# Prompt logits in pairs on row halves, a split first load, and four products moved to DVE

**Profiler page.** The page is one execution under the profiler, slowest core; times in us unless marked ns, Lnnn a source line. Parts: engine busy times, 40 slices in busy tenths (PEclk is TensorE's granted clock), DMA queues, the critical chain, the costliest instruction groups (busy, mean ns, idle before and its releaser), DMA issues.

```text
span 1772.8 us, 28029 instructions
## 1 busy us (share of the span) xinstructions
PE 1758.3 (99%) x9914; PEld 1722.3 (97%) x9914; DVE 1075.5 (61%) x1906; ACT 707.1 (40%) x1131; POOL 295.1 (17%) x420
## 2 busy tenths in 40 slices
PE   9999999999999999999999999999999999999998
PEld 8989999999999999999999999999999889999998
DVE  7897755544588755554476665554447877555533
ACT  5365433333377433333222333333323564333331
POOL 5253200001216400001100210000131444000011
PEclk9999999999999999999999999999999999999999
DMA  8312333333333433334334333333355113433441
GB/s 296 112 60 73 118 118 118 118 131 131 119 119 97 143 121 121 123 113 140 131 119 130 113 127 118 118 118 128 124 158 199 62 61 107 136 125 118 130 142 60
DMA packets 63846, 216.97 MB, mean 122 GB/s; under 512 B 7153, under 2 KB 8769, under 8 KB 63521
## 3 DMA queue, kind: packets, MB, share of 16 engines
q1 hardware_dynamic: 59520, 202.25, 34.8%
q0 software_dynamic: 3280, 12.12, 2.3%
q10 hardware_dynamic: 976, 1.70, 0.3%
HBM read 212.38 MB, written 3.66 MB: 122 GB/s over the span
## 4 chain that ended last, share of the span: by engine, by line
PE 95%; DVE 2%; issue 1%; ACT 1%; DMA 0%; POOL 0%; DVEq 0%; ACTq 0%; POOLq 0%
PE bank L789 29%; PE bank L788 28%; PE bank L787 28%; PE bank L967 1%; PE bank L948 1%; PE bank L950 1%; PE bank L949 1%; PE bank L1012 1%; PE bank L991 1%; DVE w_lo L1406 1%; PE bank L973 0%; PE bank L890 0%; PE bank L1018 0%; DMA x<-in_x_t 0%; PE bank L1026 0%
## 5 line engine op out<-in xcount | busy, mean ns | idle before, releaser
L1406 DVE TENSOR_TENSOR w_lo<-raw,w_hi 128x1024 fp32r<-128x1024 f32 x382 | 490.3, 1288 | 306.9 <-ACT w_hi L1126 305.3
L787 PE MATMUL bank<-a_hi,w_hi 128*128 128x400 f32 (+2 forms) x1936 | 673.3, 348 | 1.1 <-DVE w_lo L1406 1.1
L788 PE MATMUL bank<-a_lo,w_hi 128*128 128x400 f32 (+2 forms) x1936 | 665.8, 344 | 0.0
L789 PE MATMUL bank<-a_hi,w_lo 128*128 128x400 f32 (+2 forms) x1936 | 665.4, 344 | 0.0
L1126 ACT ACTIVATE w_hi<-raw 128x1024 fp32r<-128x1024 f32 x382 | 400.0, 1052 | 345.9 <-PE bank L789 337.9
L787 PEld LDWEIGHTS bank<-a_hi,w_hi 128*128 128x128 f32 (+1 forms) x1936 | 362.5, 187 | 5.3 <-issue 1.2
L789 PEld LDWEIGHTS bank<-a_hi,w_lo 128*128 128x128 f32 (+1 forms) x1936 | 364.9, 188 | 0.7
L788 PEld LDWEIGHTS bank<-a_lo,w_hi 128*128 128x128 f32 (+1 forms) x1936 | 362.7, 187 | 2.6
L789 PE MATMUL bank<-h_hi,w_lo 128*128 128x400 f32 (+1 forms) x704 | 240.8, 342 | 0.0
L788 PE MATMUL bank<-h_lo,w_hi 128*128 128x400 f32 (+1 forms) x704 | 240.1, 341 | 0.0
L787 PE MATMUL bank<-h_hi,w_hi 128*128 128x400 f32 (+1 forms) x704 | 239.2, 340 | 0.0
(11 more groups left out here) (262 smaller groups left out, 1795.3 us busy)
## 6 DMA issues: line engine op xcount, KB each, us to landing
raw<-in_w_all SPq DMA_DIRECT2D x382, 512.0 KB, 3.4
bias_p<-rel_scratch POOLq DMA_DIRECT2D x2, 2176.0 KB, 11.2
k_s<-in_ck_t POOLq DMA_DIRECT2D x4, 512.0 KB, 8.3
v_c<-in_cv POOLq DMA_DIRECT2D x2, 1024.0 KB, 15.2
ki_s<-in_cki_t POOLq DMA_DIRECT2D x4, 256.0 KB, 5.3
x<-in_x_t SPq DMA_DIRECT2D x2, 400.0 KB, 6.4
x<-in_x_t ACTq DMA_DIRECT2D x2, 400.0 KB, 6.9
out_v_t<-v_f POOLq DMA_DIRECT2D x2, 400.0 KB, 4.7
```

Of the source, the lines that this page charges most:

```text
L787: pe.matmul(out, wh, hi[:, kc, c0:T], start=(first and n == 0), stop=False)
L788: pe.matmul(out, wh, lo[:, kc, c0:T], start=False, stop=False)
L789: mm = pe.matmul(out, wl, hi[:, kc, c0:T], start=False, stop=(last and n == len(blocks) - 1))
L1406: nc.vector.tensor_tensor(w_lo[:, s, :], raw[:, s, :], w_hi[:, s, :].bitcast(F32), ALU.subtract).then_inc(lo_ready, 1)
```

**Timings so far.**

| | before |
|---|---|
| median of 3 runs | 1774.59 us (1774.51 to 1774.62) |
| the profiled execution's own time | 1774.61 us |
| its span in the profile | 1772.8 us |
| granted TensorE clock, mean | 0.999 of full speed |
| PE busy | 1758.3 us (99%) |
| DVE / ACT / POOL busy | 1075.5 (61%) / 707.1 (40%) / 295.1 us (17%) |
| chain that ended last | PE 95%, DVE 2%, issue 1%, ACT 1%; L967 1.1% |
| DVE busy from 79 to 100 us (layer 0's first logits) | 18.57 of 21.00 us |
| DVE busy from 140 to 160 us | 14.87 of 20.00 us |
| PE busy from 79 to 100 us | 20.18 of 21.00 us |

**Computes.**

```python
for l in range(DEPTH):                       # D_MODEL 1024, 16 heads of 64, 4 key heads
    xn = rmsnorm(x, norm_mix[l])
    ...
    x = x + out
    x = x + swiglu(rmsnorm(x, norm_ffn[l]), f_wg[l], f_wu[l], f_wd[l])

# attention: the logits, before bias, mask of the selected keys and softmax
logits = jnp.einsum('qgrd,qkgd->qgrk', qg, kg).astype(jnp.float32) * HEAD_DIM ** -0.5
...
# recurrent block: its end
_, h = lax.associative_scan(lru_combine, (a, u), axis=1)
out = (h.astype(xn.dtype) * y_branch) @ w_out + b_out      # y_branch = gelu(xn @ w_y + b_y)
```

**Modification.**

1. `prompt_pair` issues the prompt logits of both key heads of one query row together: each is a product over 64 rows, on rows 0 to 63 and on rows 64 to 127, into the two logit banks. It waits until both banks are free. 2. At the start the first two token chunks load alone, the first weight unit is split in two halves of 512 columns, parameters go on the SP queue, and 17 products of ones replace 24. 3. In the recurrent block the first four products with the gelu branch are DVE's, ahead of a regrouped ACT and DVE order, and the gate's blocks wait for one bank at a time.

```diff
-WARM_UP, TAIL_BUSY = 24, 5
+WARM_UP, TAIL_BUSY = 17, 5
@@ sync
+            sp.dma_start(par[:], params).then_inc(in_par, 16)
             load(None, 0, 0)
@@ gpsimd, recurrent
+                    pool.wait_ge(yh_ready, 4)
                     pool.tensor_tensor(y_b[:, m, :], y_b[:, m, :], qq[:, m, :], ALU.mult).then_inc(yh_ready, 1)
...
-                    for m in range(0 if what is merge else 4, CH):
+                    for m in range(4, CH):
@@ tensor
+                    if i is None and u == 0 and b == 4:
+                        pe.wait_ge(lo_ready, 1)
...
+                def free_logits(n):
                     if n < 2:
                         pe.wait_ge(evacuated, t0 + 12 + n)
                     else:
                         pe.wait_ge(lg_ready, IB[a] + n - 1)
+                    return logit_bank(a, n)
+                def prompt_pair(n):
+                    _, gp, (t, gi, r) = ITEMS[a][n]
+                    keys = width(ITEMS[a][n])
+                    pe.wait_ge(evacuated, t0 + 9 + 4 * gp + r + 1)
+                    both = [free_logits(n), free_logits(n + 1)]
+                    for half in range(2):
+                        rows = slice(64 * half, 64 * half + 64)
+                        pe.matmul(both[half][:, 0:keys], q_t[rows, 4 * gp + r, 128 * t:128 * t + 128], kz[rows, half, gp, 0:keys],
+                                  start=True, stop=True).then_inc(lg_done, 1)
...
-                        mm = pe.matmul(ps, q_t[:, 4 * gp + r, 128 * t:128 * t + 128], kz[:, gi, gp, 0:keys], start=True, stop=True)
+                        if what[1] == 0:
+                            prompt_pair(n)
+                        return
@@ tensor, recurrent
-                            pe.wait_ge(gate_out, 4 * m)
+                                pe.wait_ge(gate_out, 4 * m - 3 + g)
@@ scalar
-            act.dma_start(par[:], params).then_inc(in_par, 16)
-            for n in (0, 2):
-                act.dma_start(x[:, 2 * n:2 * n + 2, :], x_t[:, 2 * n:2 * n + 2, :]).then_inc(in_x[n], 16)
+            act.dma_start(x[:, 0, :], x_t[:, 0, :]).then_inc(in_x[0], 16)
+            act.dma_start(x[:, 1, :], x_t[:, 1, :]).then_inc(in_second, 16)
+            act.dma_start(x[:, 4:6, :], x_t[:, 4:6, :]).then_inc(in_x[2], 16)
...
-                          [(gelu, m) for m in range(4)], [(gelu, 4), (merged_high, 0), (merged_high, 1)],
-                          [(merged_high, 2), (merged_high, 3), (gelu, 5)], [(gelu, 6)], [(gelu, 7), (merged_high, 4)],
+                          [(gelu, m) for m in range(4)], [(merged_high, m) for m in range(4)] + [(gelu, 4)],
+                          [(gelu, 5)], [(gelu, 6)], [(gelu, 7), (merged_high, 4)],
...
-            split(None, 0, 0)
-            for m in range(CH):
+            act.wait_ge(in_x[0], 16)
+            normed(None, 0, None, a_hi, P_NMIX)
+            act.wait_ge(raw_in[0], 16)
+            nc.scalar.activation(w_hi[:, 0, 0:512], raw[:, 0, 0:512], ACT.Copy).then_inc(first_hi, 1)
+            act.wait_ge(in_second, 16)
+            normed(None, 1, None, a_hi, P_NMIX)
+            nc.scalar.activation(w_hi[:, 0, 512:1024], raw[:, 0, 512:1024], ACT.Copy).then_inc(hi_ready, 1)
+            for m in range(2, CH):
@@ vector
+                def merge(m):
+                    dve.wait_ge(tail, 3 * m + (5, 3)[m % 2])
+                    dve.wait_ge(gelu_ready, m + 1)
+                    nc.vector.tensor_tensor(y_b[:, m, :], y_b[:, m, :], qq[:, m, :], ALU.mult).then_inc(yh_ready, 1)
...
-                          [], [(merged_low, 0), (merged_low, 1)], [(merged_low, 2), (merged_low, 3), (recur, 4)],
+                          [(merge, m) for m in range(4)], [(merged_low, m) for m in range(4)], [(recur, 4)],
```

More of the change, by code:

```diff
@@ L423, in program @@
         pv_done = sem("pv_done")
+        first_hi, first_lo, in_second = sem("first_hi"), sem("first_lo"), sem("in_second")
         few_ready, v_spread, rinv_ready = sem("few_ready"), sem("v_spread"), sem("rinv_ready")
@@ L777, in unit @@
                 s = u % RING
-                pe.wait_ge(lo_ready, aff(i, k, u + 1))
+                if i is None and u == 0:
+                    pe.wait_ge(first_lo, 1)
+                else:
+                    pe.wait_ge(lo_ready, aff(i, k, u + 1))
                 hi, lo = rhs
@@ L954, in dense @@
                         mm.then_inc(half_done, 1)
-                def logits(n):
-                    kind, gp, what = ITEMS[a][n]
-                    keys = width(ITEMS[a][n])
+                def free_logits(n):
                     if n < 2:
@@ L962, in logits @@
                         pe.wait_ge(lg_ready, IB[a] + n - 1)
-                    ps = logit_bank(a, n)[:, 0:keys]
-                    if kind == "prompt":
-                        t, gi, r = what
-                        pe.wait_ge(evacuated, t0 + 9 + 4 * gp + r + 1)
-                        mm = pe.matmul(ps, q_t[:, 4 * gp + r, 128 * t:128 * t + 128], kz[:, gi, gp, 0:keys], start=True, stop=True)
-                    elif kind == "sample":
+                    return logit_bank(a, n)
[8 more added lines that the diff above has]
+                                  start=True, stop=True).then_inc(lg_done, 1)
+                def logits(n):
+                    kind, gp, what = ITEMS[a][n]
+                    keys = width(ITEMS[a][n])
+                    if kind == "prompt":
+                        if what[1] == 0:
+                            prompt_pair(n)
+                        return
+                    ps = free_logits(n)[:, 0:keys]
+                    if kind == "sample":
                         b = what
@@ L1056, in recurrent @@
                         pe.wait_ge(xc_fed, 2 * m + 2)
-                        if m:
-                            pe.wait_ge(gate_out, 4 * m)
-                        else:
+                        if not m:
                             pe.wait_ge(rstd_ready, 2 * l + 1)
                         for g in range(4):
+                            if m:
+                                pe.wait_ge(gate_out, 4 * m - 3 + g)
                             unit(None, u0 + k, 0, [(2 * g, 2 * m), (2 * g + 1, 2 * m + 1)], (b_hi, b_lo), 0, bank[4 + g],
@@ L1901, in _ @@
             dve.wait_ge(in_par, 16)
-            split(None, 0, 0)
-            for m in range(CH):
+            dve.wait_ge(in_x[0], 16)
+            normed(0, a_hi, a_lo, P_NMIX)
+            dve.wait_ge(first_hi, 1)
+            nc.vector.tensor_tensor(w_lo[:, 0, 0:512], raw[:, 0, 0:512], w_hi[:, 0, 0:512].bitcast(F32), ALU.subtract).then_inc(first_lo, 1)
+            dve.wait_ge(in_second, 16)
+            normed(1, a_hi, a_lo, P_NMIX)
+            dve.wait_ge(hi_ready, 1)
+            nc.vector.tensor_tensor(w_lo[:, 0, 512:1024], raw[:, 0, 512:1024], w_hi[:, 0, 512:1024].bitcast(F32),
+                                    ALU.subtract).then_inc(lo_ready, 1)
+            for m in range(2, CH):
                 if m % 2 == 0:
```

**Estimate beforehand.** TensorE was taken to bound the kernel, busy for 1758.3 of 1772.8 us. Pairs 2.5 us, start about 1 us and recurrent block 1.3 us were summed to 4.8 us gained, so 1769.8 us, range 1764.5 to 1774.0 us.

**Outcome.** About level: a run takes 0.32% more time than it did.

The changed kernel takes 1780.14 us (median of 8 runs, 1780.03 to 1780.65) against 1774.56 us before on the same chip: a ratio of 1.0032, 95% interval 1.0022 to 1.0041. It is slower by 5.6 us. The profiled execution took 1780.06 us, its span is 1778.3 us, 5.5 us more than the span before.

A forecast was written before the change was run, and what follows sets the result against it.

The forecast's parts named there:

- the pairs: Prompt logit products issued in pairs on row halves: counted as 2.5 us gained, after change-over losses and slightly longer DVE waits.
- grow a little: TensorE's waits on DVE, 1.4 us before, grow slightly because a pair waits for both banks; no separate size given.
- Three instruction times to a pair instead of four: Prompt logit pairs: overlap shortens each pair by one instruction, saving about 5.5 us over 16 pairs of each width.
- the reading: Four column-half products (L1012) took 1.01 us; read as one half's second instruction running beside the other's first.
- The change-over: Full-array product after column-half work took 0.65 instead of 0.46 us; part paid at 32 pairs loses 2 to 3 us.
- The way to the other side: Each of 32 pairs pays 0.2 us on entry and exit, 12.8 us, giving about 1779.5 us; over 0.2% slower: chance 0.10.
- The start: Kernel start: a single token chunk lands near 5.3 instead of 7.36 us, ACT gets two weight halves; about 1 us gained.
- The recurrent block: TensorE waits 1.5 us there for products' lower parts; with DVE making the first four products, 1.3 us comes back.

**Why the prediction was wrong.**

The forecast was 1769.8 us, faster by 4.8 us; measured were 1780.14 us, slower by 5.6 us. The main cause of the measured outcome is the wait that pairing brings: the first product of a pair may not start until both logit banks are free. In a kernel without pairs and without half rows, that one stricter wait alone raised the time from 1771.54 to 1780.73 us, and with it TensorE's waits on the reduction with which DVE empties a logit bank from 1.4 to 8.7 us. With the prompt logits alone put back, the changed kernel took those 1771.54 us: the pairs, counted as 2.5 us gained, cost 8.6 us.

- **The failed step: that the waits on DVE, 1.4 us before, "grow a little".** They grew to 10.2 us, and the first pairs' wait for the copy of the queries out of their second bank grew from 0.8 to 2.5 us. The forecast saw DVE busy for 18.57 of 21.00 us and took the remaining slack for a small cost. But the kernel before ran well because the two banks let a product wait for the reduction of two steps earlier, so that DVE could be a whole step late. The pair waits for the reduction of the last step; DVE's normalising, selection rounds and weight splits lie between a pair's two reductions, TensorE stands until they are done, and then DVE stands until the next pair gives it a product. From 79 to 100 us TensorE fell from 20.18 to 17.54 us busy and DVE from 18.57 to 17.05 us. The order on DVE shares in it: with the selection rounds and weight splits moved behind the second reduction, the same work took 1777.22 us.

- **Three instruction times to a pair instead of four: the size came out, the order did not.** The forecast let the second instruction of one product run beside the first of the other, 3 x 0.23 = 0.69 us for 272 keys; measured were 0.66 us. But the trace of the changed kernel has the first instructions of a pair's two products start 6 or 7 ns apart, in all 32 pairs. They run side by side from the start, and a pair lasts no longer than a half-row product issued alone (0.65 us). The column halves that the reading came from did the same before the change: the eight instructions at 1448.93 us start in twos, 5 to 7 ns apart. So only two instruction times are left, and what fills the rest is the change-over, the time that going from full-array to half-row products and back takes: 0.2 us at a pair's entry (0.66 against 0.46 us, 0.45 against 0.25 us) and 0.2 us in the dense product behind it (0.37 against 0.17 us). That the sum fits is luck. The Trainium skill, TensorE: Matmul & The Clock Gate, section "Why this matters for your kernels", has small products in separate row groups run concurrently, with starts within 4 ns. The trace agrees that they do, here with 6 or 7 ns and for plain fp32 products of two instructions each.

- **The change-over: under-sized.** 2 to 3 us were taken off for 32 pairs. With the pieces above a 272-key pair and the dense product behind it take 1.03 us against 1.09 us for two full products (0.66 + 0.37 against 2 x 0.46 + 0.17), and a 144-key pair 0.83 against 0.68 us (0.45 + 0.38 against 2 x 0.25 + 0.18). As an estimate from them, the overlap saves about 11.4 us over all pairs instead of 5.5 us, and the change-over costs 12.8 us (32 x 0.4). By these pieces half rows gain nothing, and the runs agree within their noise: pairs over all 128 rows took 1781.00 us, pairs on half rows 1780.14 us. The row read as a product right behind column-half work, 0.65 us at 1397.44 us, stands in the trace behind a full-array transposing product; one that does stand behind column halves took as much (0.66 us at 1394.95 us).

- **The way to the other side named a time of 1779.5 us, near the measured one, for a reason that did not carry it.** It was the change-over between half rows and the full array. That cost exists: with half-row products each at its own step, a product took 0.65 instead of 0.46 us and the one behind it 0.37 instead of 0.17 us, and the kernel 1788.18 us. In pairs it is paid once for two products and set off by their overlap, and pairs over all 128 rows, without it, took 1781.00 us. The nearness is luck.

- **The start: right in size, by another path.** About 1 us was forecast; the second weight unit's first product started 1.08 us earlier (13.91 to 12.83 us). The forecast let a single chunk land near 5.3 us, which no run shows; the first one was there when ACT began on it at 3.74 us. The chain begins with a later chunk pair that lands at 7.3 us, after which ACT has six roundings left (3.23 us) instead of eight (4.27 us).

- **The recurrent block: right.** 1.3 us were forecast; TensorE's wait for the products' lower parts went from 1.5 to 0.2 us. The stretch from layer 0's first silu to the last one before 800 us became 1.9 us shorter, and TensorE's idle time in it fell by 1.6 us in all (1.98 to 0.35 us). Start and recurrent block together, with the prompt logits put back, gave 1771.54 us against 1774.55 us before.

The Trainium skill, TensorEngine Tiling (Array Packing), section "PSUM Bottleneck", says that packing speeds TensorE up but not the emptying of PSUM, which may become the limit. The bank waits did grow here, from 1.4 to 10.2 us, but not because packing made TensorE faster: the stricter wait alone, without packing, brought them to 8.7 us.

**What to carry to other kernels.**

Where two engines pass work through two buffers, an edit that needs both buffers at once removes the step by which they could run apart; price it by the slower engine's whole work between two releases, not by its mean slack. Before pairing instructions, look at what the consumer does between its two uses, and test the stricter wait by itself: it is one number. Where products overlap only at the price of a change-over, count it on both sides of every pair. And read an overlap from the starts of single instructions, not from the sum of a group.

**What the runs showed of the hardware that was not expected.**

A product on 64 of the 128 rows, between full-array products, was dearer than one on all of them, and cost on both sides of the change. With half-row products issued one at a time, the product of 272 keys took 0.65 us and the full-array product after it 0.37 us; over all rows these are 0.46 and 0.17 us. TensorE was busy for 1776.0 instead of 1755.9 us. A second half-row product on the other 64 rows came at almost no time: the pair took 0.66 us. The cost at the entry is not the half rows' alone, since a product over all rows behind column halves took 0.66 us before the change.

A stand of TensorE of 2.61 us was followed by a lower clock. In the kernel with all of DVE's other work moved behind a pair's second reduction, the timeline of PE shows the stand (start us, us, engine, line; in brackets the idle time before and what ended it):

```profile
124.31 1.90 PE L1047 MATMUL bank<-few_t,v_tok 128*128 128x512 f32 x2 [2.61 <-DVE few_t L1638]
```

and the windows around it show busy times and the granted clock (the number behind POOL's count):

```profile
121.00:124.00 3.00, 0.70 (x7) 0.51 (x5) 2.87 (x13) 1.15 (x5) 2.02 (x4) 1.00 0.62 175
124.00:127.00 3.00, 2.69 (x6) 0.83 (x6) 0.24 (x2) 0.74 (x4) 0.00 (x0) 0.59 0.00 0
127.00:130.00 3.00, 3.00 (x14) 2.05 (x14) 2.10 (x11) 2.11 (x8) 1.64 (x4) 0.84 0.00 0
130.00:133.00 3.00, 2.22 (x16) 1.43 (x15) 2.74 (x13) 1.95 (x7) 2.02 (x5) 1.00 0.00 0
```

TensorE had been busy for 0.70 of 3.00 us; then the mean granted clock was 0.59 for 3 us and 0.84 for the next 3 us, that is, for a part of them at the lower of its two levels, 1.2 instead of 2.4 GHz. The two L1047 instructions behind the stand took 1.04 and 1.06 us, where those of the changed kernel took 0.59 to 0.70 us. The many waits of the changed kernel's two attention cores, none over 1.4 us, left the clock at 1.00 in every 3 us between 79 and 145 us and between 1382 and 1448 us. The seven runs of the kernel with the long stand fit a price of some 2 us: three with a mean granted clock of 0.999 took 1778.72 to 1779.31 us, four with 0.997 or 0.998 took 1780.53 to 1781.92 us. So a long stand can cost more than its own time.
